# The second block's attention heads issued between the weight tiles of w_in_2 and w_out_2

## The edit

The slots of w_in_2 stand in another order, and those of w_kvb and w_qb (now four slots of 384 columns) stand between its fifth and its sixth slot. The units M0, M1, D0 and D1 run one after another on banks 4 to 7, 11 or 12 beats apart, each step of a unit issued behind a weight tile; D1 reaches into w_out_2. The mixed rows are transposed as units end, in the beats 45, 56, 68 and 75, and w_out_2 takes its tiles in the order 0 to 15 twice. Buffers move so that all of this fits. In both w_down stages the last four sources are awaited one by one.

```diff
-    W2_C = [4096, 3584, 4608, 0, 512, 1024, 1536, 2048, 2560, 3072]
...
-    N_WO2 = row_tiles(a["w_out_2"][0], *MIX2_ORDERS)
...
+    W2_C = [O_QI, O_CKV, O_QI + 512, O_CQ, O_QD, O_KD, O_VD, O_QD + 512, O_KD + 512, O_VD + 512]
...
+    SLOTS2 = []
+
+    def slot_2(kind, i, w, nk, c0, width=BANK):
+        SLOTS2.append((kind, i, len(weights), nk, width))
+        col_tiles(w, nk, c0, width)
...
+    for s in range(5):
+        in2_slot(s)
+    for i in range(4):
+        slot_2("kvb", i, a["w_kvb_2"][0], 2, BANK * i)
+    for i in range(4):
+        slot_2("qb", i, a["w_qb_2"][0], 4, 384 * i, 384)
+    for s in range(5, 10):
+        in2_slot(s)
+    N_W2 = SLOTS2[0][2]
+    N_WO2 = row_tiles(a["w_out_2"][0], range(KD), range(KD))
...
-    IDX_STARTS = (8, 21)
+    IDX_STARTS = (5, 16)
+    STARTS2 = {"M0": 30, "M1": 41, "D0": 52, "D1": 64}
+    BEFORE2 = {"M1": "M0", "D0": "M1", "D1": "D0"}
+
+    MIX2_AT = {"M0": 45, "M1": 56, "D0": 68, "D1": 75}
+    MIX2_KTS = {"M0": range(0, 4), "M1": range(4, 8), "D0": range(8, 12), "D1": range(12, 16)}
+    MIX2_NEXT = {"M0": "M1", "M1": "D0", "D0": "D1"}
...
         units.append(dict(
-            name=f"D{g}", p=g, par=g, diff=False, normed=False, nkts=(1, 2), scale=128 ** -0.5, buf=work2[g], q=qk(O_QD), k=qk(O_KD),
...
         units.append(dict(
-            name=f"M{g}", p=g, par=g, diff=False, normed=False, nkts=(1, 2), scale=192 ** -0.5, buf=work2[g],
...
+            name=f"M{g}", p=1, par=g, diff=False, normed=False, nkts=(1, 2), scale=192 ** -0.5, buf=work2,
+            q=two(lambda i, m, g=g: (i * S + m * P, QM[g][:, m, i * P:(i + 1) * P])),
+            k=two(lambda i, m, g=g: (i * S + m * P, KM[g][:, m, i * P:(i + 1) * P])),
...
-        name="X", p=0, par=0, diff=False, normed=False, nkts=(2, 2), scale=128 ** -0.5, buf=work2[0],
+        name="X", p=0, par=0, diff=False, normed=False, nkts=(2, 2), scale=128 ** -0.5, buf=work2,
...
-        def row_ends(name, n0, nk, parts, between=None):
+        def row_ends(name, n0, nk, parts, between=None, ready=None):
 
             ends = range(2 * nk - 4, 2 * nk)
             for c in ends:
+                if ready:
+                    ready(c)
                 T.wait_ge(*s_lo.at(n0 + c))
                 ins = half_tile(name, n0 + c, 1, *parts(c), (0,), c == nk, c == 2 * nk - 1)
             ins.then_inc(*s_y.next(name, 0))
@@ -611,9 +661,7 @@
                 T.wait_ge(*s_srcl.at(name, c))
                 T.wait_ge(*s_lo.at(n0 + c))
                 half_tile(name, n0 + c, c // nk, *parts(c), range(MT), c % nk == 0, c % nk == nk - 1).then_inc(*s_mm.next(n0 + c))
-            for c in range(2 * nk - 4, 2 * nk):
-                T.wait_ge(*s_srcl.at(name, c))
-            row_ends(name, n0, nk, parts)
+            row_ends(name, n0, nk, parts, None, lambda c: T.wait_ge(*s_srcl.at(name, c)))
...
+        def heads_2(name, t):
+            step = t - STARTS2[name]
+            if step == 0:
+                if name == "M0":
+                    T.wait_ge(*s_padc.at("kr"))
+                    T.wait_ge(*s_ixr.at(1, 3))
+                    T.wait_ge(*s_ixv.at(1, 3))
+                    T.wait_ge(*s_post.at("b2", QB_X[1]))
+                else:
+                    T.wait_ge(*s_ov.at(BEFORE2[name], 1))
+                if name == "M1":
+                    T.wait_ge(*s_post.at("b2", QB_X[3]))
+                T.wait_ge(*(s_rope.at("mla", int(name[1]), 1) if name[0] == "M" else s_rope.at("kd", int(name[1]), 1)))
+            if step == 6 and name in BEFORE2:
+                T.wait_ge(*s_mixv.at(2, BEFORE2[name], 1))
+            if step == 8 and name[0] == "D":
+                T.wait_ge(*s_post.at("b2", IN2_X[6 if name == "D0" else 9]))
+            unit_step(U[name], step)
+
+        def mix2_transposes(key):
+            T.wait_ge(*(s_ng.at(MIX2_NEXT[key], 1) if key in MIX2_NEXT else s_ov.at(key, 1)))
+            transposes(4, [(k * S + m * P, pj[:, m, mix2_col(kt):mix2_col(kt) + P])
+                           for k, kt in enumerate(MIX2_KTS[key]) for m in range(MT)]).then_inc(*s_mixt.next(2, key))
+
...
+            for name in STARTS2:
+                heads_2(name, t)
+            for key in MIX2_AT:
+                if t == MIX2_AT[key]:
+                    mix2_transposes(key)
+
+        for t in range(-24, N_WO2 - BEAT2):
+            kind, i, n0, nk, _ = SLOTS2[slot2_of[t]]
+            j = BEAT2 + t - n0
...
+                    T.wait_ge(*s_post.at("b2", slot2_of[t] - 2))
+                if kind != "in2":
+                    T.wait_ge(*(s_ltl.at("kv", 0) if kind == "kvb" else s_ltl.at("q", 1)))
+            if t < -16:
                 T.wait_ge(*s_hl.at(H_W2, max(j, 1)))
-            col_tile(N_W2[0] + 24 + t, j, KD, 2 * (s % 2), h_hi, h_lo)
...
+            col_tile(BEAT2 + t, j, nk, 2 * (slot2_of[t] % 2), hi, lo)
+            block_2(t)
+
+
+        out2_parts = lambda c: mix2_parts(c % 16)
+
+        for c in range(28):
+            n, idx = N_WO2 + c, c % 16
+            if c < 16 and c % 2 == 0:
+                T.wait_ge(*s_mixv.at(2, ("M0", "M1", "D0", "D1")[c // 4], c % 4 // 2))
+            T.wait_ge(*s_lo.at(n))
+            if c == 0:
+                T.wait_ge(*s_post.at("b2", IN2_X[8]))
+                half_tile("mix", n, 0, *out2_parts(0), (0,), True, False)
+                T.wait_ge(*s_post.at("b2", IN2_X[9]))
+                half_tile("mix", n, 0, *out2_parts(0), (1,), True, False).then_inc(*s_mm.next(n))
...
-        T.wait_ge(*s_rope.at("kd", 1))
-        for v in range(20):
-            unit_step(U["D0"], v)
-            unit_step(U["D1"], v - 1)
-            if v == 10:
-                T.wait_ge(*s_ov.at("D0", 1))
-                T.wait_ge(*s_rope.at("mla", 1))
-            if v == 11:
-                T.wait_ge(*s_ov.at("D1", 1))
-            unit_step(U["M0"], v - 10)
-            unit_step(U["M1"], v - 11)
-
-
```

More of the change, by code:

```diff
@@ L186, in build @@
     pj = sb("proj_2", "big", 0, [MT, IN2])
-    cq_hi = sb("cq_hi", "big", 40 * KB, [6, S], F32R)
+    qiT = sb("q_idx_T", "big", 40 * KB, [8, P])
+    rel = [sb("idx_relu0", "big", 44 * KB, [4, S]), sb("idx_relu1", "acc", 0, [4, S])]
+    cq_hi = sb("cq_hi", "big", 48 * KB, [6, S], F32R)
     cq_lo = sb("cq_lo", "big", 54 * KB, [6, S], F32R)
-    cq_junk = sb("cq_junk", "big", 46 * KB, [512])
-    qr = sb("mla_q_rope", "h", 28 * KB, [MT, 8, 64])
+    cq_junk = sb("cq_junk", "rope", 0, [512])
+    score = sb("score", "acc", 4 * KB, [S])
+    kept = sb("score_left", "acc", 5 * KB, [S])
+    rope_c = [sb("rope_t2", "acc", 6 * KB, [256])] + [sb(f"rope_v{i}", "acc", 7 * KB + KB // 2 * i, [128]) for i in range(2)]
     pad = sb("padded_keys", "acc", 8 * KB, [MT, 2, P])
@@ L194, in build @@
     selb = sb("selection", "acc", 14 * KB, [MT, S])
[L195 to L204, removed]
+    mla_k0 = sb("mla_k0", "rope", 0, [MT, 512])
+    mla_v0 = sb("mla_v0", "rope", 4 * KB, [MT, 512])
+    KM = [mla_k0[:, :, :], pj[:, :, O_QD + 512:O_QD + 1024]]
+    VM = [mla_v0[:, :, :], pj[:, :, O_KD + 512:O_KD + 1024]]
+    QM = [pj[:, :, O_VD:O_VD + 512], pj[:, :, O_VD + 512:O_VD + 1024]]
+    qr = sb("mla_q_rope", "big", 60 * KB, [MT, 8, 64])
+    qrT = sb("q_rope_T", "acc", 8 * KB, [2, S])
+    work2 = [sb(f"w2_{n}", region, o * KB, [TILE]) for n, region, o in (("qT", "big", 40), ("kT", "big", 44), ("s0", "acc", 0), ("s1", "big", 48))]
+    mix0 = [sb("mix_0_hi", "rope", 0, [4, S], F32R), sb("mix_0_lo", "rope", 4 * KB, [4, S], F32R)]
+    mix1 = [sb("mix_1_hi", "big", 52 * KB, [4, S], F32R), sb("mix_1_lo", "big", 56 * KB, [4, S], F32R)]
     qx = sb("cross_q", "big", 0, [MT, 512])
@@ L432, in mix_bank_parts, with mix2_parts @@
         return [part.rearrange("p k n -> p (k n)") for part in both]
+    mix2_col = lambda kt: O_QI + kt * P if kt < 8 else O_QD + (kt - 8) * P
+    def mix2_parts(kt, n=1):
+        src, k = (mix0, kt) if kt < 4 else (mix1, kt - 4) if kt < 8 else ((h_hi, h_lo), kt)
+        return [part[:, k:k + n, :].rearrange("p k n -> p (k n)") for part in src]
     def x_half(m, c):
@@ L480, in sync_program @@
                 dst = raw[r][:, 0:2 * width].rearrange("p (k n) -> p k n", k=2) if width else raw[r][:, :]
+                if i in w_also:
+                    also, c0 = w_also[i]
+                    Y.dma_start(dst[:, :, c0:width], also).then_inc(*s_raw[r].next(f))
+                    dst = dst[:, :, 0:c0]
             elif i < 64:
@@ L553, in pool_program @@
         rows_of_halves("mix", (X_SLOT["mix"], X_SLOT["mix"] + 2))
-        for m in range(MT):
-            for i, n in enumerate((512, 256)):
+        for i, n in ((1, 256), (0, 512)):
+            for m in range(MT):
                 G.wait_ge(*s_sqs.at("latent", m, i))
@@ L916, in tensor_program, with latents, padded @@
         x_transposes(H_W2, 3, 1)
-        for t in range(-24, 56):
-            s, j = (t + 24) // 8, t % 8
+        def latents(kind):
+            bank, blocks = (4, (4, 5)) if kind == "kv" else (4, range(4))
+            T.wait_ge(*s_ltv.at(1, kind))
```

(249 more changed lines are left out.)

170 lines of the change are left out of this document (33 added, 137 removed).

## The program it belongs to

```python
h = rmsnorm_2(x, g_mix)
c_q, c_kv, k_rope, q_d, k_d, v_d, q_idx, k_idx, w_idx = jnp.split(h @ w_in, offsets, axis=-1)
# a: 8 heads over latents (w_qb, w_kvb), chunk-causal mask
q = (rmsnorm_2(c_q, g_cq) @ w_qb).reshape(b, s, 8, 128 + 64)
kv = (rmsnorm_2(c_kv, g_ckv) @ w_kvb).reshape(b, s, 8, 128 + 128)
sc = (einsum('bqhd,bkhd->bhqk', q_nope, k_nope) + einsum('bqhr,bkr->bhqk', q_rope, k_rope)) * scale
# bb: 8 heads over the 64 keys that an indexer (q_idx, k_idx, w_idx) picks for each row
sc = einsum('bqhd,bnqhd->bhqn', q_d, k_sel) * 128 ** -0.5
x = x + concat([a, bb], -1) @ w_out
x = x + memory_cross_attention(rmsnorm_2(x, g_cross), ...)
x = x + square(relu(rmsnorm_2(x, g_mlp) @ w_up)) @ w_down
```

## Baseline

| | |
|---|---|
| median of 3 runs | 2513.46 us (2513.29 to 2517.32) |
| the profiled execution's own time | 2510.71 us |
| its span | 2509.4 us |
| TensorE busy | 2405.9 us, 96% of the span |
| VectorE busy | 1631.0 us, 65% |
| ScalarE busy | 1211.2 us, 48% |
| mean granted TensorE clock | 0.987 |
| chain that ended last | TensorE 83%, VectorE 8%, DMA 3% |

### Its profile

The page is one execution under the profiler, slowest core; times in us unless marked ns, Lnnn a source line. Parts: engine busy times, 40 slices in busy tenths (PEclk is TensorE's granted clock), DMA queues, the critical chain, the costliest instruction groups (busy, mean ns, idle before and its releaser), DMA issues.

```text
span 2509.4 us, 28558 instructions
## 1 busy us (share of the span) xinstructions
PE 2405.9 (96%) x11175; PEld 1998.2 (80%) x11175; DVE 1631.0 (65%) x1806; ACT 1211.2 (48%) x1671; POOL 74.5 (3%) x112
## 2 busy tenths in 40 slices
PE   5989999989999999999999999898999999999998
PEld 4777778868888888888878888787788888888886
DVE  7989798778875766655565675554644454555654
ACT  4545556444434444455555455544544444555553
POOL 3000210000000000000000000000000000000000
PEclk8999999989999999999999999999999999999999
DMA  9998887868785566666646655153566666665553
GB/s 338 386 373 294 305 289 242 283 219 282 257 282 173 178 202 186 190 194 190 197 152 197 181 162 183 31 188 118 168 185 185 185 188 188 201 193 193 193 193 109
DMA packets 219638, 530.25 MB, mean 211 GB/s; under 512 B 16570, under 2 KB 19008, under 8 KB 218864
## 3 DMA queue, kind: packets, MB, share of 16 engines
q1 hardware_dynamic: 218560, 526.71, 65.1%
q0 software_dynamic: 640, 0.63, 0.1%
q10 hardware_dynamic: 304, 1.09, 0.1%
HBM read 526.26 MB, written 2.10 MB: 211 GB/s over the span
## 4 chain that ended last, share of the span: by engine, by line
PE 83%; DVE 8%; DMA 3%; issue 2%; ACT 2%; POOL 1%; DVEq 0%; ACTq 0%; POOLq 0%
PE ps L569 26%; PE ps L571 26%; PE ps L570 26%; PE ps L565 2%; DVE ada_acc L1506 1%; DVE wlo L1492 1%; DMA raw<-in_w_in 1%; DVE silu_gate L1847 1%; PE ps L692 1%; PE ps L715 1%; DVE ada_acc L1519 1%; ACT whi L1073 1%; DMA raw<-in_w_v_cross 1%; PE ps L639 1%; DVE neg_max L1638 1%
## 5 line engine op out<-in xcount | busy, mean ns | idle before, releaser
L1073 ACT ACTIVATE whi<-raw 128x1024 fp32r<-128x1024 f32 (+1 forms) x802 | 848.2, 1059 | 1143.1 <-PE ps L571 1058.0
L1492 DVE TENSOR_TENSOR wlo<-raw,whi 128x1024 fp32r<-128x1024 f32 (+1 forms) x802 | 974.2, 1219 | 473.7 <-ACT whi L1073 472.2
L569 PE MATMUL ps<-whi,h_hi 128*128 128x512 f32 (+1 forms) x2144 | 848.2, 396 | 13.5 <-DVE h_lo L1567 5.7
L571 PE MATMUL ps<-wlo,h_hi 128*128 128x512 f32 (+1 forms) x2144 | 836.9, 390 | 0.0
L570 PE MATMUL ps<-whi,h_lo 128*128 128x512 f32 (+1 forms) x2144 | 836.3, 390 | 0.0
L569 PEld LDWEIGHTS ps<-whi,h_hi 128*128 128x128 f32 x2144 | 404.9, 189 | 100.2 <-DVE h_lo L1567 6.6
L571 PEld LDWEIGHTS ps<-wlo,h_hi 128*128 128x128 f32 x2144 | 404.4, 189 | 84.5
L570 PEld LDWEIGHTS ps<-whi,h_lo 128*128 128x128 f32 x2144 | 405.1, 189 | 80.8 <-issue 0.7
L569 PE MATMUL ps<-whi,src_hi 128*128 128x512 f32 x864 | 336.4, 389 | 4.3 <-DVE src_lo L1585 4.3
L571 PE MATMUL ps<-wlo,src_hi 128*128 128x512 f32 x864 | 336.2, 389 | 0.0
L570 PE MATMUL ps<-whi,src_lo 128*128 128x512 f32 x864 | 336.1, 389 | 0.0
(11 more groups left out here) (275 smaller groups left out, 1477.6 us busy)
## 6 DMA issues: line engine op xcount, KB each, us to landing
raw<-in_w_up SPq DMA_DIRECT2D x216, 512.0 KB, 3.8
raw<-in_w_down SPq DMA_DIRECT2D x216, 512.0 KB, 4.2
raw<-in_w_ada SPq DMA_DIRECT2D x192, 512.0 KB, 6.0
raw<-in_w_in SPq DMA_DIRECT2D x168, 512.0 KB, 4.6
raw<-in_w_gate SPq DMA_DIRECT2D x88, 512.0 KB, 3.8
raw<-in_w_out SPq DMA_DIRECT2D x64, 512.0 KB, 4.3
raw<-in_w_k_cross SPq DMA_DIRECT2D x8, 512.0 KB, 9.4
raw<-in_w_v_cross SPq DMA_DIRECT2D x8, 512.0 KB, 8.6
```

The source lines that it names most:

```text
L569: T.matmul(dst, ah, bh, start=first, stop=False)
L571: return T.matmul(dst, ah, bl, start=False, stop=last)
L1073: A.activation(whi[n % SPLIT][:, 0:size], raw[f % RAW][:, 0:size], ACT.Copy).then_inc(*s_hi.next(n))
L1492: V.tensor_tensor(wlo[n % SPLIT][:, 0:size], raw[w_fetch[n] % RAW][:, 0:size], r32(whi[n % SPLIT][:, 0:size]), ALU.subtract).then_inc(*s_l ...
```

## Forecast, written ahead of the run

The prediction took TensorE, busy for 96% of the span, to bound the kernel. Gains of 11.0 + 2.4 + 4.3 = 17.7 us, less about 2 us, took 2513.5 to 2497.8 us; it predicted 2498 us, range 2492 to 2505 us.

## On the chip

The kernel now needs 0.77% less time.

| | before | after |
|---|---|---|
| median | 2513.38 us (4 runs) | 2493.92 us (4 runs, 2491.8 to 2496.79) |
| ratio, 95% interval | | 0.9923, 0.9911 to 0.9935 |
| the profiled execution's own time | 2510.71 us | 2496.79 us |
| its span | 2509.4 us | 2495.5 us |
| TensorE busy | 2405.9 us | 2407.8 us |

The kernel is 19.5 us faster (16.3 to 22.4 us by the interval). TensorE's busy time has hardly moved (+1.9 us); what went is idle time, 103.5 us (2509.4 - 2405.9) before and 87.7 us after.

The account below looks back on a forecast made before the run.

Parts of the forecast that it names:

- the w_down ends: Both ends of w_down: awaiting the last sources singly removes nearly all of TensorE's 4.3 us wait.
- Waits of the heads: Second block's heads, standing alone: TensorE's waits between unit steps, 11.0 us in all, should be covered by weight tiles.
- the new order of slots and buffers: Rival in the experiments: the other order of slots, latents and buffers gained, wherever the heads stand; no chance given.
- The tiles between two steps: Between two steps of a head unit: a weight tile of 12 matmuls, 12 x 0.39 = 4.7 us, should cover the waits.
- Slower transposes: Softmax-weight transposes in the second block's heads: 325 ns against 276 ns between weight tiles; 48 give back 2.4 us.
- a half tile of 2.3 us: Ends of w_down: each singly awaited source is due a half tile, 2.3 us, later than the one before.
- The 2 us set against it: Loss of about 2 us: late unit steps hold the tiles behind them, and smaller w_qb tiles bring 24 matmuls more.
- the way to a slower kernel: Unit steps late on VectorE: five waits of 1.5 us in each of four units, 30 us back, about 2526 us.

## Looking back

### Why the prediction was right

**The main cause.** The second block's heads used to run with nothing beside them, and TensorE waited for VectorE and ScalarE between their steps; now weight tiles of w_in_2 and w_out_2 fill those waits. The same heads cost 51.8 us when they stood alone (2512.87 us with them, 2461.04 us with the four units left out) and 39.5 us between the tiles (2493.92 and 2454.44 us): 12.3 of the 19.5 us, and 11.6 us by marks in single traces. The rest is the w_down ends, 4.8 us by the trace (with that edit alone the kernel before took 2505.4 us, 7.5 us less, 4.5 to 9.3 by the interval), and what single executions differ by.

**Waits of the heads, 11.0 us forecast.** This was the largest term and it held: the waits of 11.0 us are gone from the trace, and one of 1.0 us has come in their place. It was not all the heads', though: with the four units left out of the kernel before, 1.1 us ahead of the transposes of the mixed rows and 0.6 us at the start of w_out_2 remained, so that 9.4 us were waits of the heads. That the covering does it, and not the new order of slots and buffers, is shown by leaving the heads out of both kernels: then the stretch from the first w_down to the cross-attention takes 383.6 us in the old order and 382.6 us in the new. Running the units D0 and D1 alone again in the new order, one behind the other, brought the time back to 2515.45 us, with 13.9 us of new waits and 5.5 us of matmul time lost to the lower clock. The Trainium skill, Perfetto Trace Analysis, section Optimization Strategy, says that where the most-contended engine changes over time, performance may be improved by interleaving those regimes. The runs agree as to the gain, 12.3 us, but TensorE stayed the busiest engine in the heads (48.9 of the 60 us from 1560 to 1620, ScalarE 34.5 us): what was covered is waiting, not another engine's load.

**The tiles between two steps, 4.7 us forecast.** The prediction reckoned a tile at 12 x 0.39 us, taking the duration of a matmul for the distance between two. That step was wrong. TensorE's instructions in the changed kernel show it (start us, duration us):

```profile
1474.97 0.59 PE L740 MATMUL ps<-k_rope_T,q_rope_T 128*128 128x256 f32 x2
...
1475.63 0.40 PE L618 MATMUL ps<-whi,h_lo 128*128 128x512 f32 x1
...
1478.13 0.39 PE L617 MATMUL ps<-whi,h_hi 128*128 128x512 f32 x1
...
1486.30 1.47 PE L752 MATMUL ps<-ident,w_s 128*128 128x128 f32 x12
```

A matmul lasts 0.39 us in the middle of such a stream, but the next starts 0.23 us after it: from 1475.63 to 1478.13 there are 11 starts, 0.227 us each, and a tile is 12 x 0.227 = 2.7 us. One such tile is shorter than the longest wait, 4.3 us ahead of the first transposes of the softmax weights. The conclusion survived because a unit's steps stand further apart than the prediction said: four tiles lie between its scores and these transposes, so that in the rows above the last scores start at 1474.97 us and the transposes at 1486.30 us, 11 us later, with no wait. The Trainium skill, Trainium Kernel Development and Optimization, section Performance Expectations, warns that matmul busy time is a bad metric for how close a kernel is to its roofline, because matmuls are pipelined; the trace agrees, with 0.39 us of duration at a distance of 0.23 us.

**Slower transposes, 2.4 us forecast.** The prediction multiplied the 49 ns by which these transposes lasted longer in the heads by 48. The cause was real, a clock granted at 0.93 and 0.90 in two stretches of 10 us, but these cost 1.7 us, and the clock was at its full level throughout the mixer afterwards. The transposes say the same: behind the idle time of 4.33 us 24 of them took 4.50 us together, and at the pace of the changed kernel (12 in 1.47 us) they would have taken some 2.8 us (an estimate), 1.7 us less. The term was too large for the same reason as the tile: durations that overlap were added.

**The w_down ends, 4.3 us forecast.** The two stages are 2.4 us shorter each, 4.8 us together, and with the sources awaited one by one and nothing else changed in the kernel before they take the same 239.6 and 348.4 us as in the changed one. The forecast spoke of a half tile of 2.3 us between the sources; it is 6 x 0.227 = 1.4 us. Three of these, 4.1 us ahead of the last source, still cover the wait, 2.2 us at most.

**The 2 us set against it.** They were for late steps of the units and for smaller tiles in w_qb. No step of a unit made TensorE wait in the changed profile, so the way to a slower kernel (five waits of 1.5 us in each unit) did not open. The smaller tiles cost something: these two matmuls of 384 columns stand seven starts apart.

```profile
1432.55 0.34 PE L618 MATMUL ps<-whi,cq_lo 128*128 128x384 f32 x1
...
1433.79 0.33 PE L619 MATMUL ps<-wlo,cq_hi 128*128 128x384 f32 x1
```

That is 1.24 / 7 = 0.177 us a matmul, and 96 x 0.177 - 72 x 0.227 = 0.7 us. With the terms as measured the sum is 10.0 + 1.7 + 4.8 - 0.7 = 15.8 us, where 15.7 us were forecast (17.7 less 2). That the two agree to 0.1 us is luck: two terms were too large by 1.7 us together, the w_down ends too small by 0.5 us and the reserve too large by 1.3 us. By stretches of the trace the change gained 12.6 + 4.8 = 17.4 us; 1.6 us of it is not assigned, and the two kernels without heads differ by 1.0 us in the same stretch, about what the same stretch of the same program differed by between two executions (435.8 and 436.9 us). The other 2.1 us to the measured 19.5 us lie within its interval.

### What to carry to other kernels

Where one engine is busy nearly always, look for the stage in which it works alone with a chain of other engines, and put that chain's steps between work that waits for nothing; what it gains is the idle time that ends in that stage, and here also 1.7 us of clock, not the stage's length (39.5 us of the 51.8 us remained as work). Awaiting the last operands one by one, each where it is used, is a small edit with a gain that can be read beforehand from one row of waits. Add distances between starts, not durations, when matmuls overlap.

### What the runs showed of the hardware

- A matmul's cost in a stream of float32 products did not fall in step with its columns: 0.227 us from start to start at 512 columns and 0.177 us at 384, where 0.170 us would be in proportion. The Trainium skill, TensorE: Matmul & The Clock Gate, section Back-to-back issue gap, has 216 ns for an isolated gap at 512 columns and 131 ns as the sustained figure; this trace is near the first and shows nothing like the second.
- The granted clock in the cross-attention unit, whose steps no edit touched, was 0.83 in the kernel before and 0.76 in the changed one, and the unit took 20.2 and 21.6 us. In the four other profiles it was 0.83 three times (19.9 to 20.1 us; the sources alone, and both kernels without heads) and 0.77 once (21.9 us, with D0 and D1 alone). Each is one profiled execution; why the clock fell further in two of them was not tried.
- The first block, with the same steps ahead of its w_down in all six profiles, reached it at 1055.6 to 1060.7 us. Differences of a few microseconds between single executions say nothing here; marks around the edited stretch do, to about 1 us.
